# Second slabs split at other places, and fewer unread products, at the stage heads of a long fp32 kernel

## The chip, the cores and the metric

One core of one Trainium2 chip runs the whole program in one launch. The metric is the device time of one execution in microseconds (us). The engines are TensorE (PE, with its weight loads as PEld), VectorE (DVE), ScalarE (ACT), GpSimd (POOL) and SyncE (SP, which here only issues DMA).

## The reference, cut to what matters

Two small networks run one behind the other on 512 tokens of width 1024. Every part begins in the same way: a root-mean-square norm of the residual `h`, a gain and a shift, and then a matrix product with a large weight.

```
x = modulate(rms_norm(h, norm_g), shift, scale)      # over 1024 features
h = h + 0.5 * gate * (silu(x @ w_gate) * (x @ w_up)) @ w_out        # ffn, four times
h = h + gate * dilated_mixer(x, w_qkv, ...)          # x @ w_qkv is 1024 x 9216
shared = shared_kv(x, w_kv, ...)                      # 1024 x 768, then compression
h = h + gate * nsa_mixer(x, *shared, w_qg, ...)
h = h + hybrid_mixer(x, w_in, ...) ; h = h + peer_ffn(x, w_q, ...)
```

The parts in order are: ffn00, dilated attention (projection qkv, output projection awo), ffn01, shared kv (wkv), ffn10, sparse attention (projection wq, output projection bwo), ffn11, the mixer (win, wout), and the expert layer (peer).

## The kernel before, in words

**Slabs.** All large weights lie in DRAM as 331 slabs of 128 x 2048 fp32 (1 MB). A slab goes through two buffers in turn (slab number modulo 2). SP loads it into `raw` (`load_slab`, it waits for the semaphore `raw_free`). ScalarE rounds it into `w_hi` (`split_hi`, L104). VectorE makes the rest `w_lo = raw - w_hi` (`split_lo`, L112), and counts `raw_free` up. TensorE waits for that count (`slab_ready`) and computes each fp32 product as three products of rounded parts: hi x hi, hi x lo, lo x hi. `slab_used` tells ScalarE that a `w_hi` buffer may be overwritten. `FIRST[name]`, called `f`, is a stage's first slab; f+1 is what this text calls the second slab.

**The end of a stage.** Seven stages end with `norm_total` (ffn00, awo, ffn01, ffn10, bwo, ffn11, wout): TensorE sums the squares of the new `h` (matmuls with one column, L323), ScalarE takes the root (`norm_std`, L346), VectorE the reciprocal (`norm_rinv`, L359), and TensorE spreads it over all partitions (`norm_spread`, L366, four 128x128 matmuls, in the trace 8 records). Around it stand products that nobody reads (`unread_products`, L314): 7 ahead of the sums, 3 ahead of the spread, 3 behind it. In the six of these stages after ffn00, VectorE makes the low part of the next stage's second slab behind `norm_rinv`; its high part was made by ScalarE just before `norm_std`. Each stage is a block of its own: the engines meet at its end, GpSimd clears the stage's semaphores, and the next block begins.

**The head of a stage.** TensorE begins with `norm_start`, 5 unread products. The eight tiles of `h` (128x512) then go through three steps: VectorE scales tile t into a staging buffer (L392; `h` lies in SBUF, the spread reciprocal in PSUM), ScalarE rounds it into `x_hi` (`norm_high`, L374), VectorE subtracts into `x_lo` (L398; both inputs lie in SBUF). This is `norm_low`; the order on VectorE is scale 0, scale 1, low 0, scale 2, low 1, and so on, with two staging buffers, so that scale t+2 waits for low t. TensorE takes the tiles as they come with the first slab (`mm3_tile`: per tile 4 matmuls of 512 columns with `x_hi`, then, behind the wait for `x_lo`, 2 more; `mm3_tile_moving` in qkv and wq: 8 and 4 for a slab that holds only half of the contraction, tiles 0 to 3). It then needs the second slab.

**Exceptions.** In ffn00 (the first stage behind the start) the second slab is split amid the tiles, through the argument `between`: ScalarE behind tile 2, VectorE behind tile 4. In qkv both halves of the second slab are made behind all eight tiles, as the first work of the loop over groups. The slab loads, the order on each engine and the waits are all written out by hand; no scheduler moves anything.

Of the kernel before, what the change touches and what calls it, by code (L numbers as in the profile page):

```python
# [287 lines left out]
SUM_BANK = 7  # L288
# [28 lines left out]
def norm_total(k, pe, total, rb=SUM_BANK):  # L317
    x, w = k.xh[:, 0, 0:P], k.xl[:, 0, :]
    pe.wait_ge(k.n["h"], KT * k.norms + 2)
    unread_products(k, 0, x, w, 7)  # L320
    pe.wait_ge(k.n["summed"], KT * k.norms + KT - 1)
    for b in range(NB):
        last = k.nc.tensor.matmul(bank(k, SUM_BANK, 1, b), total[:, b * P:(b + 1) * P], k.ones[:, 0:1],  # L323
                                  start=b == 0, stop=b == NB - 1)
    last.then_inc(k.n["summed"], 1)
    unread_products(k, 0, x, w, 3)
    norm_spread(k, pe, rb, k.norms + 1)
    unread_products(k, 0, x, w, 3)

# [105 lines left out]
def stage_ffn(k, name, norm, gate, d=None, ada_base=None):  # L435
# [7 lines left out]
    with ExitStack() as ctx:  # L443
# [22 lines left out]

        if ada:
            @blk.gpsimd
            def _(gp):
                ada.load_c(gp, d)  # L470
                with gp.Fori(0, 3) as i:
                    for m in range(2 * KT):
                        ada.load(gp, d, i, m)
# [24 lines left out]
        def _(ve):  # L498
# [5 lines left out]
            def up(i, c, it):  # L504
# [12 lines left out]
                split_lo(k, i, f + c + 2)  # L517
            norm_low(k, ve, sil, norm[0], norm[1], SUM_BANK, between=None if f > 0 else lambda: split_lo(k, 0, f + 1))
            if ada:
                ve.wait_ge(ada.s["c"], 1)  # L520
# [17 lines left out]
            norm_rinv(k, ve)  # L538
            if f > 0:
                split_lo(k, 0, f + n_in + n_out + 1)  # L540

# [74 lines left out]
def stage_project_dilated(k, d, hf, norm, qkT, vt, vw, mask):  # L616
# [5 lines left out]
    with ExitStack() as ctx:  # L622
# [85 lines left out]
        def _(act):  # L708
            act.sem_inc(s["trc"], 4)
            if hf == 0:  # L710
                norm_high(k, act, rot, norm[1])
            with act.Fori(0, 3) as g:
                for c in range(3):
                    split_hi(k, 3 * g, f + 2 * c + 1)
                    if c > 0:
# [5 lines left out]
                    for r in range(NB if c < 2 else 0):  # L721
                        n = 8 * g + 4 * c + r
                        wait_proj(act, g, c, r)
                        nc.scalar.activation(sq[:], bank(k, r), ACT.Square).then_inc(s["sq"], 1)
                        act.wait_ge(s["var"], n + 1)
                        nc.scalar.activation(ss[:], ss[:], ACT.Sqrt).then_inc(s["std"], 1)

        @blk.vector
        def _(ve):
            V = nc.vector  # L730
            ve.sem_inc(s["freed"], 4)
            if hf == 0:
                norm_low(k, ve, rot, norm[0], norm[1], SUM_BANK, permuted=True)
            ve.wait_ge(s["const"], 32)
            with ve.Fori(0, 3) as g:
                for c in range(3):
                    split_lo(k, 3 * g, f + 2 * c + 1)
                    if c == 2:
# [15 lines left out]
                    for r in range(NB + 1):  # L754
# [16 lines left out]
                        if r > 0:  # L771
# [5 lines left out]
                            V.tensor_tensor(rot[:, r - 1, :], a[:], b[:], ALU.add).then_inc(s["rot"], 1)  # L777
                            ve.wait_ge(s["rot"], n)
    k.heads += hf == 0

# [193 lines left out]
def stage_out_projection(k, name, gate, permuted=False, attention=True, saved=False, lru=None, rb=SUM_BANK):  # L974
# [4 lines left out]
    with ExitStack() as ctx:  # L979
# [63 lines left out]
        def _(ve):  # L1043
# [38 lines left out]
            norm_rinv(k, ve)  # L1082
            split_lo(k, 0, f + 5)
    k.norms += 1
# [17 lines left out]
def stage_shared_kv(k, d, mod):  # L1102
# [6 lines left out]
    with ExitStack() as ctx:  # L1109
# [17 lines left out]
        def tok(c0, n):  # L1127
            return k.ps[:].rearrange("p (b n) -> p b n", b=8)[:, 0:NB, c0:c0 + n]
        k2 = k.ps[0:NC, 7 * T:7 * T + 2 * HD].rearrange("p (h d) -> p h d", h=2)

        @blk.sync
# [160 lines left out]
def stage_project_nsa(k, d, norm, qT, gates, rs, kk, kc, vz, vcb, qs, causal, mcmp):  # L1292
# [3 lines left out]
    with ExitStack() as ctx:  # L1296
# [155 lines left out]
        def _(ve):  # L1452
            V = nc.vector
            norm_low(k, ve, q[:, 0], norm[0], norm[1], SUM_BANK)
            ve.wait_ge(s["wgh"], 1)
# [463 lines left out]
def stage_mixer_in(k, d, norm, z, glu, acc, diag, xc, ls, consts, mx):  # L1919
# [3 lines left out]
    with ExitStack() as ctx:  # L1923
        sig = scratch(k, ctx, "mi_sig", [P, 4, T])
        s = signals(k, ctx, "mi_", ("read", "sig", "pad", "glu"))
        blk = ctx.enter_context(nc.Block(no_gpsimd_drain=True))

        @blk.sync
        def _(sp):
            two_step(sp, 8, lambda i, c: load_slab(k, sp, i, c), f + 2)  # L1930
            for dst, name in consts:
                sp.dma_start(dst[:], d[name]).then_inc(mx["const"], 16)
# [43 lines left out]
        def _(ve):  # L1976
            V = nc.vector
            V.memset(glu[:, :, 0:MARGIN], 0.0)
            V.memset(glu[:, :, MARGIN + T:], 0.0).then_inc(s["pad"], 1)
            norm_low(k, ve, sig, norm[0], norm[1], SUM_BANK)  # L1980
            split_lo(k, 0, f + 2)
            log_sigmoid(k, ve, ls, mx)
# [335 lines left out]
def stage_peer(k, d, norm, out):  # L2318
# [7 lines left out]
    with ExitStack() as ctx:  # L2326
# [134 lines left out]
        def _(gp):  # L2461
# [14 lines left out]
            def gather(count):  # L2476

                for n in range(asked[0], min(asked[0] + count, N_OPS)):
# [6 lines left out]
                    asked[0] = n + 1  # L2485

            gp.wait_ge(s["names"], HEADS)
            gather(WIDE)
# [284 lines left out]
        def _(ve):  # L2773
# [455 lines left out]
```

## Time and profile before

| what | value |
|---|---|
| median of 3 runs | 4014.19 us (4013.3 to 4015.83) |
| span of the profiled execution | 4013.5 us, 0.7 us under the median |
| granted TensorE clock, mean over the span | 0.985 of full |
| PE busy | 3869.2 us, 96% of the span |
| DVE, ACT, POOL busy | 2602.8, 1598.1, 556.3 us |

The span is from the first to the last instruction of one profiled execution. Starts in the rows below are us from its beginning. A matmul's row shows its start and a modelled length, which contains the pipeline: matmuls of 512 columns start 0.227 us apart at the full clock though each shows 0.39.

### The profile page before, as it was taken

The numbers are of one execution on the slowest core, as the hardware profiler recorded it, in microseconds if no ns is written. First come the engines' busy times: TensorE is split into PE (matmuls) and PEld (weight loads), VectorE is DVE, ScalarE is ACT, GpSimd is POOL, SyncE is SP. The second block draws the span as 40 slices with busy tenths as digits, with TensorE's granted clock in tenths as the row PEclk, the third lists the DMA queues.
The fourth block names the chain that finished last, engine by engine and source line by source line (L and its number), as shares of the span: only waits on it lengthen the run. The fifth ranks groups of instructions, "written<-read, shape, count | busy, mean of one in ns | idle before, by whom it ended". The sixth has DMA issues, their size and how long they took to land. (4 is left out here: it accounts for less than half of the span.)

```text
span 4013.5 us, 54684 instructions
## 1 busy us (share of the span) xinstructions
PE 3869.2 (96%) x19575; PEld 3241.7 (81%) x19575; DVE 2602.8 (65%) x4763; ACT 1598.1 (40%) x2237; POOL 556.3 (14%) x565
## 2 busy tenths in 40 slices
PE   7999999999999989998999999999999999999998
PEld 6888786887888878886668887668889999988886
DVE  6642776766663466427854324768998888687887
ACT  3222335335322232225863222543346666533333
POOL 1100000000110011000000000000015555233332
PEclk9999999999999989998999999989999999999999
DMA  7632321322662256323012222113349999899997
GB/s 285 228 130 94 135 98 45 112 89 79 221 224 95 109 178 226 131 89 93 1 64 95 94 100 89 64 42 117 118 170 342 350 351 348 308 353 353 352 357 271
DMA packets 140839, 702.11 MB, mean 175 GB/s; under 512 B 18791, under 2 KB 20166, under 8 KB 95182
## 3 DMA queue, kind: packets, MB, share of 16 engines
q1 hardware_dynamic: 66734, 424.29, 29.2%
q0 software_dynamic: 73952, 275.81, 19.1%
q8 instruction: 92, 1.51, 0.2%
q14 instruction: 61, 0.50, 0.0%
HBM read 637.06 MB, written 59.80 MB: 174 GB/s over the span
## 5 line engine op out<-in xcount | busy, mean ns | idle before, releaser
L112 DVE TENSOR_TENSOR w_lo<-raw,w_hi 128x2048 fp32r<-128x2048 f32 x331 | 758.5, 2292 | 700.1 <-ACT w_hi L104 697.9
L124 PE MATMUL ps<-x_hi,w_hi 128*128 128x512 f32 (+1 forms) x2768 | 1032.3, 373 | 20.4 <-DVE w_lo L112 16.0
L125 PE MATMUL ps<-x_lo,w_hi 128*128 128x512 f32 (+1 forms) x2768 | 1022.7, 369 | 0.0
L126 PE MATMUL ps<-x_hi,w_lo 128*128 128x512 f32 (+1 forms) x2768 | 1022.2, 369 | 0.0
L104 ACT ACTIVATE w_hi<-raw 128x2048 fp32r<-128x2048 f32 x331 | 632.5, 1911 | 650.0 <-PE ps L126 421.4
L124 PEld LDWEIGHTS ps<-x_hi,w_hi 128*128 128x128 f32 x2768 | 521.0, 188 | 94.6 <-issue 17.4
L125 PEld LDWEIGHTS ps<-x_lo,w_hi 128*128 128x128 f32 x2768 | 521.1, 188 | 68.3
L126 PEld LDWEIGHTS ps<-x_hi,w_lo 128*128 128x128 f32 x2768 | 520.7, 188 | 67.7
L2483 POOL DMA_INDIRECT ph_rows<-in_peer_u,ph_names x88 | 156.8, 1782 | 1201.5 <-DVE ph_names L2855 981.5
L2566 PE MATMUL ps<-w_hi,px_gh 128*128 128x512 f32 x768 | 299.0, 389 | 2.0 <-issue 1.6
L2566 PE MATMUL ps<-w_lo,px_gh 128*128 128x512 f32 x768 | 298.8, 389 | 0.0
L2566 PE MATMUL ps<-w_hi,px_gl 128*128 128x512 f32 x768 | 298.8, 389 | 0.0
L480 ACT ACTIVATE silu<-ps 128x512 f32<-128x512 f32 x88 | 52.6, 598 | 560.1 <-PE ps L126 559.0
L124 PE MATMUL ps<-hid_hi,w_hi 128*128 (+1 forms) x704 | 273.9, 389 | 0.0
L126 PE MATMUL ps<-hid_hi,w_lo 128*128 (+1 forms) x704 | 273.9, 389 | 0.0
L125 PE MATMUL ps<-hid_lo,w_hi 128*128 (+1 forms) x704 | 273.9, 389 | 0.0
L133 PE MATMUL ps<-w_hi,x_hi 128*128 128x512 f32 (+1 forms) x672 | 257.2, 383 | 7.1 <-DVE w_lo L112 4.8
L134 PE MATMUL ps<-w_lo,x_hi 128*128 128x512 f32 (+1 forms) x672 | 255.7, 380 | 0.0
L135 PE MATMUL ps<-w_hi,x_lo 128*128 128x512 f32 (+1 forms) x672 | 255.6, 380 | 0.0
L510 DVE TENSOR_TENSOR silu<-silu,ps 128x512 f32<-128x512 f32 x88 | 60.4, 687 | 285.9 <-ACT silu L480 285.9
L184 DVE SCALAR_TENSOR_TENSOR ada_ring<-ada_ring,ps 128x1024 f32<-128x1024 f32 x160 | 187.7, 1215 | 19.6 <-DMA ada_ring<-in_w_ada 13.5
L2566 PEld LDWEIGHTS ps<-w_hi,px_gh 128*128 128x128 f32 x768 | 144.2, 188 | 32.6 <-issue 1.9
(432 smaller groups left out, 5661.6 us busy)
## 6 DMA issues: line engine op xcount, KB each, us to landing
raw<-in_slabs SPq DMA_DIRECT2D x331, 1024.0 KB, 4.9
ada_ring<-in_w_ada POOLq DMA_DIRECT2D x160, 512.0 KB, 5.6
act_dram<-px_act SPq DMA_DIRECT2D x64, 384.0 KB, 6.6
gate_dram<-ps_g SPq DMA_DIRECT2D x12, 2048.0 KB, 11.6
px_g<-gate_dram POOLq DMA_DIRECT2D x32, 768.0 KB, 8.1
px_ai<-act_dram POOLq DMA_DIRECT2D x64, 384.0 KB, 6.5
h_dram<-h SPq DMA_DIRECT2D x2, 2048.0 KB
h<-h_dram SPq DMA_DIRECT2D x2, 2048.0 KB, 8.2
```

What stands on the lines that cost most here:

```text
L104: k.nc.scalar.activation(k.whi[:, c % 2, :], k.raw[:, c % 2, :], ACT.Copy).then_inc(k.hi_in, 1)
L112: nc.vector.tensor_tensor(k.wlo[:, c % 2, :], k.raw[:, c % 2, :], k.whi[:, c % 2, :].bitcast(F32), ALU.subtract).then_inc(k.raw_free, 1)
L124: mm(out, hi, rhs_hi, start=start, stop=False)
L125: mm(out, hi, rhs_lo, start=False, stop=False)
L126: return mm(out, lo, rhs_hi, start=False, stop=stop)
L133: mm(out, x_hi, hi, start=start, stop=False)
L134: mm(out, x_hi, lo, start=False, stop=False)
L135: return mm(out, x_lo, hi, start=False, stop=stop)
L184: ve.scalar_tensor_tensor(slot, slot, 1.0, self.c, ALU.mult, ALU.mult, accum_out=k.mod[:, bass.ds(16 * i + m + 8 * self.base, 1)]).then_in ...
L510: nc.vector.tensor_tensor(sil[:, c % 2, :], sil[:, c % 2, :], bank(k, 2 + c % 2), ALU.mult).then_inc(prod_ready, 1)
L2483: gp.indirect_dma_start(row_of(n), None, d["peer_u" if n < P else "peer_v"], bass.IndirectOffsetOnAxis(names[:, n % P:n % P + 1], 0)).then ...
L2566: last = nc.tensor.matmul(bank(k, 2 * r + dh), x, w[:, slot, at:at + T], start=first and half == 0 and n == 0, stop=final and half == 1 an ...
```

## The change

Six things are edited.

- `norm_total` loses the 3 unread products behind the spread. Its 7 and 3 others stay, and so do the 5 of `norm_start`.
- The stages ffn01, ffn10, ffn11 and the output projections lose the `split_lo` of the next stage's second slab behind `norm_rinv`. Its `split_hi` stays where it was.
- In five heads (ffn01, wkv, ffn11, win, peer) GpSimd makes that low part with the same tensor_tensor (`second_lo`). VectorE waits for it behind `norm_low` (`second_lo_done`), so that the count in `raw_free` stays in order. In ffn01 it stands behind GpSimd's load of the rows of c and ahead of its loads of `w_ada`.
- In wq VectorE makes it amid the tiles, behind low 4.
- In qkv both halves are moved amid the tiles: ScalarE behind tile 2, VectorE behind low 4. The first of the three groups is written out for both engines, and the loop runs over the other two.
- ffn10 behind wkv is as it was (wkv makes its second slab in its own tail).

```diff
+def second_lo(k, gp, f):
+    gp.wait_ge(k.hi_in, f + 2)
+    k.nc.gpsimd.tensor_tensor(k.wlo[:, (f + 1) % 2, :], k.raw[:, (f + 1) % 2, :], k.whi[:, (f + 1) % 2, :].bitcast(F32),
+                              ALU.subtract).then_inc(k.raw_free, 1)
+
+
+def second_lo_done(k, ve, f):
+    ve.wait_ge(k.raw_free, f + 4)
...
@@ norm_total
     unread_products(k, 0, x, w, 3)
     norm_spread(k, pe, rb, k.norms + 1)
-    unread_products(k, 0, x, w, 3)
@@ stage_ffn
-        if ada:
-            @blk.gpsimd
-            def _(gp):
+        by_gpsimd = name in ("ffn01", "ffn11")
+
+        @blk.gpsimd
+        def _(gp):
+            if ada:
                 ada.load_c(gp, d)
+            if by_gpsimd:
+                second_lo(k, gp, f)
+            if ada:
                 with gp.Fori(0, 3) as i:
...
             norm_low(k, ve, sil, norm[0], norm[1], SUM_BANK, between=None if f > 0 else lambda: split_lo(k, 0, f + 1))
+            if by_gpsimd:
+                second_lo_done(k, ve, f)
...
             norm_rinv(k, ve)
-            if f > 0:
-                split_lo(k, 0, f + n_in + n_out + 1)
@@ stage_project_dilated, scalar
+            def group(g, first=False):
                 for c in range(3):
-                    split_hi(k, 3 * g, f + 2 * c + 1)
+                    if not (first and c == 0):
+                        split_hi(k, 3 * g, f + 2 * c + 1)
...
+            if hf == 0:
+                norm_high(k, act, rot, norm[1], lambda: split_hi(k, 0, f + 1))
+                group(0, True)
+                with act.Fori(0, 2) as g:
+                    group(g + 1)
@@ stage_project_dilated, vector
-            if hf == 0:
-                norm_low(k, ve, rot, norm[0], norm[1], SUM_BANK, permuted=True)
...
+            if hf == 0:
+                norm_low(k, ve, rot, norm[0], norm[1], SUM_BANK, permuted=True, between=lambda: split_lo(k, 0, f + 1))
+            ve.wait_ge(s["const"], 32)
+            if hf == 0:
+                group(0, True)
+                with ve.Fori(0, 2) as g:
+                    group(g + 1)
@@ stage_out_projection
             norm_rinv(k, ve)
-            split_lo(k, 0, f + 5)
@@ stage_shared_kv (and in the same way stage_mixer_in and stage_peer)
+        @blk.gpsimd
+        def _(gp):
+            second_lo(k, gp, f)
...
             norm_low(k, ve, ct, mod[0], mod[1], SUM_BANK)
+            second_lo_done(k, ve, f)
@@ stage_project_nsa
-            norm_low(k, ve, q[:, 0], norm[0], norm[1], SUM_BANK)
+            norm_low(k, ve, q[:, 0], norm[0], norm[1], SUM_BANK, between=lambda: split_lo(k, 0, f + 1))
```

What this does to the order, at three places. First VectorE from the end of ffn01 into the head of wkv, before (line numbers of the kernel before; a branch row is where an engine leaves a block or enters one):

```order
L308 TENSOR_TENSOR ada_ring<-ada_ring,silu 128x512 x2
L359 RECIPROCAL norm_r<-norm_r 128x4
L112 TENSOR_TENSOR w_lo<-raw,w_hi 128x2048
L443 UNCONDITIONAL_BRANCH
L1227 UNCONDITIONAL_BRANCH
L392 SCALAR_TENSOR_TENSOR cmp_t<-h,gain,ps 128x512 x2
L398 SCALAR_TENSOR_TENSOR x_lo<-cmp_t,mod,x_hi 128x512
```

The same place on VectorE in the changed kernel, whose line numbers are some ten to forty higher:

```order
L318 TENSOR_TENSOR ada_ring<-ada_ring,silu 128x512 x2
L368 RECIPROCAL norm_r<-norm_r 128x4
L452 UNCONDITIONAL_BRANCH
L1261 UNCONDITIONAL_BRANCH
L401 SCALAR_TENSOR_TENSOR cmp_t<-h,gain,ps 128x512 x2
L407 SCALAR_TENSOR_TENSOR x_lo<-cmp_t,mod,x_hi 128x512
```

And GpSimd at that place in the changed kernel (it had no work in wkv before; the ISA rows are the clears of ffn01's semaphores):

```order
L452 UNCONDITIONAL_BRANCH
L71 ISA x9
L1161 UNCONDITIONAL_BRANCH
L118 TENSOR_TENSOR w_lo<-raw,w_hi 128x2048
L1139 UNCONDITIONAL_BRANCH
```

The low part has left VectorE's end of ffn01 and stands on GpSimd, behind the meeting of the engines and nine clears, beside VectorE's first tiles.

The third place is VectorE in the head of qkv, before, from low 3 on:

```order
L398 SCALAR_TENSOR_TENSOR x_lo<-dp_rot,mod,x_hi 128x512
L392 SCALAR_TENSOR_TENSOR dp_rot<-h,gain,ps 128x512
L398 SCALAR_TENSOR_TENSOR x_lo<-dp_rot,mod,x_hi 128x512
L392 SCALAR_TENSOR_TENSOR dp_rot<-h,gain,ps 128x512
L398 SCALAR_TENSOR_TENSOR x_lo<-dp_rot,mod,x_hi 128x512
L392 SCALAR_TENSOR_TENSOR dp_rot<-h,gain,ps 128x512
L398 SCALAR_TENSOR_TENSOR x_lo<-dp_rot,mod,x_hi 128x512 x2
L735 UNCONDITIONAL_BRANCH
L735 ISA
L112 TENSOR_TENSOR w_lo<-raw,w_hi 128x2048
```

and in the changed kernel:

```order
L407 SCALAR_TENSOR_TENSOR x_lo<-dp_rot,mod,x_hi 128x512
L401 SCALAR_TENSOR_TENSOR dp_rot<-h,gain,ps 128x512
L407 SCALAR_TENSOR_TENSOR x_lo<-dp_rot,mod,x_hi 128x512
L112 TENSOR_TENSOR w_lo<-raw,w_hi 128x2048
L401 SCALAR_TENSOR_TENSOR dp_rot<-h,gain,ps 128x512
L407 SCALAR_TENSOR_TENSOR x_lo<-dp_rot,mod,x_hi 128x512
L401 SCALAR_TENSOR_TENSOR dp_rot<-h,gain,ps 128x512
L407 SCALAR_TENSOR_TENSOR x_lo<-dp_rot,mod,x_hi 128x512 x2
```

The second slab's low part now stands ahead of the last two scalings and the last three lows; wq gets the same order.

## Rows read from the trace of the kernel before

**Rows 1.** The page's costliest groups: line, busy us, mean ns, idle before, releaser

```profile
L112 DVE TENSOR_TENSOR w_lo<-raw,w_hi 128x2048 fp32r<-128x2048 f32 x331 | 758.5, 2292 | 700.1 <-ACT w_hi L104 697.9
```

**Rows 2.** Timeline of PE, end of ffn01 and head of wkv: start us, us

```profile
1380.02 1.08 PE L366 MATMUL ps<-ident,norm_r 128*128 128x128 f32 x8
1380.86 0.95 PE L314 MATMUL ps<-x_lo,x_hi 128*128 128x512 f32 x3
1382.46 1.39 PE L314 MATMUL ps<-w_hi 128*128 128x512 f32 x5 [0.65 <-PEq L443]
1384.12 0.47 PE L413 MATMUL ps<-x_hi,w_hi 128*128 128x512 f32 x1 [0.27 <-ACT x_hi L374]
```

**Rows 3.** Timeline of DVE at the same place

```profile
1379.81 2.26 DVE L112 TENSOR_TENSOR w_lo<-raw,w_hi 128x2048 fp32r<-128x2048 f32 x1
...
1384.00 0.75 DVE L398 SCALAR_TENSOR_TENSOR x_lo<-cmp_t,mod,x_hi 128x512 fp32r<-128x512 f32 x1
...
1385.46 0.75 DVE L398 SCALAR_TENSOR_TENSOR x_lo<-cmp_t,mod,x_hi 128x512 fp32r<-128x512 f32 x1
```

**Rows 4.** Timeline of PE, end of awo and head of ffn01

```profile
1010.21 1.91 PE L366 MATMUL ps<-ident,norm_r 128*128 128x128 f32 x8
...
1013.51 1.38 PE L314 MATMUL ps<-w_hi 128*128 128x512 f32 x5 [0.41 <-PEq L979]
```

**Rows 5.** Timeline of PE in qkv, first slab's end and second slab's begin

```profile
424.97 1.07 PE L431 MATMUL ps<-w_hi,x_lo 128*128 128x512 f32 x4
430.82 0.80 PE L133 MATMUL ps<-w_hi,x_hi 128*128 128x512 f32 x1 [4.78 <-DVE w_lo L112]
```

**Rows 6.** Windows in qkv: stretch, its us, busy us (count), granted clock

```profile
430.80:435.90 5.10, 5.08 (x12) 4.03 (x13) 2.90 (x4) 0.00 (x0) 0.00 (x0) 0.52 0.70 238
436.00:441.00 5.00, 5.00 (x24) 4.12 (x23) 3.19 (x8) 1.62 (x4) 0.00 (x0) 1.00 0.41 172
```

**Rows 7.** Timeline of DVE in qkv, from low 4 on

```profile
422.18 0.73 DVE L398 SCALAR_TENSOR_TENSOR x_lo<-dp_rot,mod,x_hi 128x512 fp32r<-128x512 f32 x1
422.95 1.12 DVE L392 SCALAR_TENSOR_TENSOR dp_rot<-h,gain,ps 128x512 f32<-128x512 f32 x1
...
425.80 1.63 DVE L398 SCALAR_TENSOR_TENSOR x_lo<-dp_rot,mod,x_hi 128x512 fp32r<-128x512 f32 x2
428.47 2.29 DVE L112 TENSOR_TENSOR w_lo<-raw,w_hi 128x2048 fp32r<-128x2048 f32 x1 [1.05 <-ACT w_hi L104]
```

**Rows 8.** Timeline of DVE and of PE in qkv, end of the third slab

```profile
453.34 2.29 DVE L112 TENSOR_TENSOR w_lo<-raw,w_hi 128x2048 fp32r<-128x2048 f32 x1
...
455.02 1.91 PE L695 MATMUL ps<-ident,dp_rot 128*128 128x128 f32 x16
```

**Rows 9.** Timelines of POOL and of DVE, two places in the sparse attention

```profile
1861.82 3.24 POOL L1349 CAST nsa_q<-nsa_qT 64x1024 fp32r<-64x1024 f32 x3 [44.12 <-ACT nsa_qT L1411]
...
1864.70 2.51 DVE L112 TENSOR_TENSOR w_lo<-raw,w_hi 128x2048 fp32r<-128x2048 f32 x1 [14.83 <-ACT w_hi L104]
...
1986.73 1.04 POOL L1557 CAST nsa_q<-nsa_qT 64x1024 fp32r<-64x1024 f32 x1 [5.16 <-PE ps L1570]
...
1986.70 0.69 DVE L1730 CUSTOM_DVE_ANT_0 na_sm<-ps,nsa_causal 128x512 f32<-128x512 f32 x1
...
1987.44 0.35 DVE L1736 SCALAR_TENSOR_TENSOR na_ng<-na_mx,nsa_rs 128x4 f32<-128x4 f32 x1
```

**Rows 10.** Source L1736, all of it: ns min/median/max

```profile
L1736 DVE SCALAR_TENSOR_TENSOR na_ng<-na_mx,nsa_rs x32: 164/166/351, 1885.2 to 2050.1; 128x4 f32<-128x4 f32 x32
```

**Rows 11.** Timelines of POOL and of PE or DVE, heads of ffn01 and wq

```profile
1015.10 1.89 POOL L174 DMA_DIRECT2D ada_ring<-in_w_ada  x3 [0.22 <-issue]
...
1015.33 0.75 DVE L398 SCALAR_TENSOR_TENSOR x_lo<-silu,mod,x_hi 128x512 fp32r<-128x512 f32 x1
...
1815.78 1.40 PE L314 MATMUL ps<-w_hi 128*128 128x512 f32 x5 [0.41 <-PEq L443]
...
1816.33 0.14 POOL L1342 MEMSET nq_kcp<- 64x64 f32 x1 [185.66 <-POOLq L443]
```

More of the change, by code:

```diff
@@ L709, in _ @@
             act.sem_inc(s["trc"], 4)
-            if hf == 0:
-                norm_high(k, act, rot, norm[1])
-            with act.Fori(0, 3) as g:
+            def group(g, first=False):
                 for c in range(3):
-                    split_hi(k, 3 * g, f + 2 * c + 1)
+                    if not (first and c == 0):
+                        split_hi(k, 3 * g, f + 2 * c + 1)
                     if c > 0:
@@ L726, in _ @@
                         nc.scalar.activation(ss[:], ss[:], ACT.Sqrt).then_inc(s["std"], 1)
+            if hf == 0:
[3 more added lines that the diff above has]
+                    group(g + 1)
+            else:
+                with act.Fori(0, 3) as g:
+                    group(g)
         @blk.vector
@@ L731, in _, with group @@
             ve.sem_inc(s["freed"], 4)
-            if hf == 0:
-                norm_low(k, ve, rot, norm[0], norm[1], SUM_BANK, permuted=True)
-            ve.wait_ge(s["const"], 32)
-            with ve.Fori(0, 3) as g:
+            def group(g, first=False):
                 for c in range(3):
-                    split_lo(k, 3 * g, f + 2 * c + 1)
+                    if not (first and c == 0):
+                        split_lo(k, 3 * g, f + 2 * c + 1)
                     if c == 2:
@@ L778, in _ @@
                             ve.wait_ge(s["rot"], n)
+            if hf == 0:
[5 more added lines that the diff above has]
+                    group(g + 1)
+            else:
+                with ve.Fori(0, 3) as g:
+                    group(g)
     k.heads += hf == 0
@@ L1926, in stage_mixer_in, with _ @@
         blk = ctx.enter_context(nc.Block(no_gpsimd_drain=True))
+        @blk.gpsimd
+        def _(gp):
+            second_lo(k, gp, f)
         @blk.sync
@@ L1980, in _ @@
             norm_low(k, ve, sig, norm[0], norm[1], SUM_BANK)
+            second_lo_done(k, ve, f)
             split_lo(k, 0, f + 2)
@@ L2485, in gather @@
                     asked[0] = n + 1
+            second_lo(k, gp, f)
             gp.wait_ge(s["names"], HEADS)
@@ L2913, in _ @@
             norm_low(k, ve, norm_ring, norm[0], norm[1], 5)
+            second_lo_done(k, ve, f)
             ve.wait_ge(s["const"], 48)
```

## The prediction, as it was put on record

> **What bounds the kernel now.** TensorE is busy for 96% of the span, so a change is worth what it takes from, or adds to, TensorE's path; I read the timeline of each engine at the places that the diff touches, and there asked which engine comes last. Three things are to be seen.
>
> First, the end of a stage. In ffn01 the spread's 8 records begin at 1380.02 and end at 1381.10, the 3 unread products behind it end at 1381.81 [rows 2], and VectorE's low part of the second slab ends at 1382.07 [rows 3]. TensorE's next instruction is at 1382.46, 0.39 behind VectorE, the later of the two. In awo the spread ends at 1012.12, its products run longer, and the next block begins at 1013.51, 0.41 behind TensorE's last product [rows 4]. So the meeting of the engines takes 0.4 us from whoever ends last, and the unread products and the low part both end about 0.9 to 1.0 us later than the spread, which is the last thing that anyone needs.
>
> Second, the head of qkv. TensorE is done with the first slab at 426.04, and then stands still for 4.78 us, until the second slab's low part, begun at 428.47 behind all tiles, is there [rows 5, 7]. Behind that wait the clock is low: in 430.80 to 435.90 the granted clock is 0.52, and 12 matmuls take what some 22 take at the full clock [rows 6]. Matmuls of 512 columns start (1.07 - 0.39) / 3 = 0.227 us apart at full clock [rows 5], so the 12 cost 5.1 - 2.7 = 2.4 us more.
>
> Third, the pace of the other heads. Low 0 in wkv begins at 1384.00, 1.54 us behind the block's first instruction, low 1 at 1385.46 [rows 3]: a tile in 1.46 us, while TensorE's 6 matmuls for it take 1.36. These heads are bound by VectorE, and whatever stops VectorE there moves everything behind it, since TensorE goes from the head into slabs that it is busy with without a gap.
>
> **The change, part by part.**
>
> *The end of seven stages.* Without the 3 products and without the low part, the spread is last, and the next block begins 0.4 us behind it. At the full clock, ffn01: 1381.10 + 0.40 = 1381.50 in place of 1382.46, so -0.96. At half the clock, awo: 1012.12 + 0.41 = 1012.53 in place of 1013.51, so -0.98. Both edits are needed for it: where only the products go, VectorE's low part is last in ffn01. The five others have the same instructions; one of them has somewhat shorter products, so I take 0.95 for each: 7 x 0.95 = **-6.7 us**. The reciprocal and ScalarE's root are ahead of the spread and don't count.
>
> *qkv.* VectorE's low part goes in at 422.95, behind low 4, takes 2.2, and is there at 425.2, ahead of TensorE at 426.0. (ScalarE's half behind tile 2 costs nothing: it has one instruction a tile where VectorE has two, 1.12 + 0.73 us [rows 7], and waits between them.) What is late then is the tiles: lows 6 and 7, which began at 425.80 as a pair that ended at 427.43 [rows 7], end at 429.6. The second slab needs tiles 4 to 7; each takes 3 matmuls, 0.68 us, for the first bank, so this bank is done at 429.6 + 0.7 = 430.3, against 430.82 + 5.1 = 435.9 before: -5.6. A second wait comes later: the fourth slab's low part was ready at 455.6, TensorE at 455.02 + 1.9 = 456.9 [rows 8], 1.3 us of slack. VectorE comes to it with the 2.2 us that were put into its head, so 2.2 - 1.3 = 0.9 could be lost there; as it no longer waits for the slow first bank before it goes on, I take half of that, 0.4: **-5.2 us**. The first group written out instead of looped costs code, which I cost at nothing, since the tiles cover its loading.
>
> *wq.* Its second slab was already there. The new order puts 2.2 us of VectorE ahead of low 5. TensorE takes 12 x 0.227 = 2.7 us for each of tiles 0 to 3 and VectorE 1.46. Counted from the block's start with the first tile's times of rows 2 and 3, low 5 ends at 1.54 + 0.75 + 5 x 1.46 + 2.2 = 11.8, and TensorE wants it at 1.66 + 10.9 + 0.7 = 13.2; low 7 ends at 14.1 and is wanted at 14.6. Hidden: 0; with the cover gone at most 2.2.
>
> *GpSimd in five heads.* The trace has no tensor_tensor on GpSimd. Its nearest row is the cast: 3 of 1024 elements a partition in 3.24 us, 1.05 each, with one input [rows 9]. The new instruction has 2048 elements and two inputs, so between 2.1 us (as fast as the cast for each element) and 4.2 (as fast for each element read). I take 4.2, since nothing shows that GpSimd reads two at once. The Trainium skill (GPSIMD Engine Reference, "Performance versus the Vector engine") gives 4497 ns for a tensor_tensor add on 2048 fp32 elements; the sum below would be 1.5 us larger by it. No run here shows that yet.
>
> If nothing else happened this would be hidden, as TensorE wants the second slab only 11 us behind its first tile. But look at what VectorE does beside a cast. Its low part at 1864.70 took 2.51 us in place of 2.29 (the mean of 331 [rows 1]); it began while the casts ran, up to 1865.06 [rows 9], and 2.29 counted back from its end is 1864.92. The 4-element scalar_tensor_tensor at 1987.44, two inputs in SBUF, took 0.35 us where the median is 0.166 [rows 9, 10]: it began to work at 1987.62, and the cast ended at 1987.77. So both stood still until 0.14 to 0.15 us ahead of the cast's recorded end. The custom instruction at 1986.70 reads PSUM and SBUF, ran under the same cast, and took its 0.69. A VectorE instruction with two SBUF inputs waits for the end of the GpSimd instruction; one that reads PSUM does not. The Trainium skill (SBUF — State Buffer, "SBUF: two separate sides") says the same of the port pair that the two engines share: whichever starts first has it for the whole instruction. By that rule, the trace agrees; if the pair were shared by turns, the sum would come out as the first rival below.
>
> Applied here: low t has two SBUF inputs, scale t has PSUM. GpSimd begins 0.55 us behind TensorE's first instruction (wq: 1816.33 against 1815.78 [rows 11]), while VectorE scales tiles 0 and 1. Low 0 would begin at 1.54, but waits until 0.55 + 4.2 - 0.14 = 4.6: 3.05 us late, and scale 2 waits for low 0, so the whole head is late by that. Four heads: 12.2. In ffn01 the load of c is ahead; the instruction behind it began at 1015.10, so GpSimd's part ends at 1019.16 and low 0 waits from 1015.33 [rows 11]: 3.8. Sum: **+16.0 us**. Behind VectorE's own wait (`second_lo_done`) stand the stage's further works, but it comes some 11 us into the head and costs nothing. In ffn01 the loads of `w_ada` go out 4 us later, and land before the first sum of them, which itself is 3.8 later.
>
> *The clock in these heads.* TensorE, with 5 unread products and 4 matmuls of tile 0 behind it, then stands still for about 3 us in each. Behind the 4.78 us in qkv the price was 2.4 [rows 6]; behind none it is 0. As VectorE paces these heads, some of it hides. I take half, 1.2 x 5 = **+6.0 us**.
>
> Sum: -6.7 - 5.2 + 16.0 + 6.0 = +10.1 us. On the profiled execution's 4013.5 that is 4023.6, on the median (0.7 above it) 4024.3, which is 0.25% slower. A difference under 0.2%, 8 us, is about what a measurement of this kernel can't tell from none.
>
> **The rivals.**
>
> *GpSimd doesn't stop VectorE* (the other side). The port is had by turns, or the new instruction gives it up between pieces; then its 4.2 us lie beside 11 us of tiles and only the first two terms are left: 4014.2 - 11.9 = 4002.3, faster. For it: the rows show the stop only at the last 0.2 us of a cast, and no VectorE instruction that met a GpSimd tensor_tensor. Against it: both stops end at the same distance from the end of the cast. It decides when the head's loss, with its clock, is under 11.9 / 5 = 2.4 us each. 0.2.
>
> *The stop is real but shorter.* GpSimd makes two elements as fast as one: 2.1 us; low 0 waits for 0.95 (1.7 in ffn01), 5.5 in sum, and little of the clock is lost: 4014.2 - 11.9 + 5.5 + 2 = 4010, no change. Or the wait is as forecast and the clock stays up: 4014.2 - 11.9 + 16.0 = 4018.3, no change either. 0.25 together.
>
> *The tiles' scaling is stopped too* (scale 1 reads a tile from SBUF): 0.7 us more in each head, and the whole price of the clock, 2.4, each: 4024.3 + 3.5 + 6 = 4034. 0.05.
>
> *Forecast*: the wait of about 3 us in five heads, with a part of the clock, 4019 to 4031. 0.5.
>
> **How the numbers follow.** The forecast case holds 0.5 and gives 4024.3. Its own range is 4019 to 4031. The range must reach down to the first rival, which holds 0.2, so 4002 to 4033; left out are the last rival's upper half and a gain beyond 11.9. Faster by over 0.2% (under 4006.2): 0.18, the first rival less those of its outcomes in which the clock takes some back. Slower by over 0.2% (over 4022.2): the forecast case above that line, 0.42, the last rival, 0.05, and a little of the second: 0.5. Within: 0.32.
>
> **What the changed kernel's profile would show.** The row of 8 spread matmuls is followed by the 5 products of the next block 0.4 us behind its end, at all seven places; qkv has no wait of TensorE for `w_lo` over 1.5 us in its head, and granted clock 1 in its second slab. A row POOL TENSOR_TENSOR `w_lo`, 5 of them, 4.2 us each (2 or 6 would move the sum by -11 or +9). Low 0 in the five heads begins 4 to 5 us behind the block's first instruction or shows some 4 us in place of 0.75, and TensorE waits there for `x_lo`. If low 0 keeps its 0.75 us and its place while GpSimd runs, the forecast is wrong and the first rival right. It would be wrong too if the barrier had another last engine than TensorE and VectorE, for then the first term is gone and the loss is 6.7 us larger.

## The result: 8.8 us slower

| | before | changed |
|---|---|---|
| median, runs on the same chips | 4015.4 us (21 runs) | 4024.16 us (21 runs, 4019.41 to 4028.79) |
| span of the profiled execution | 4013.5 us | 4020.0 us (its own time 4021.74) |
| granted clock over the span | 0.985 | 0.984 |

The ratio is 1.0021 (its 95% interval, given in brackets here and below, is [1.0015, 1.0027]), so the change costs 6.0 to 10.8 us. The forecast was +10.1 us and 4024.3. One of the 21 executions of the kernel before took 12000.2 us; without it the median is 4015.35, and the ratio leaves it out. The profiled execution of the changed kernel lies 2.4 us under its median, which matters for the clock's term below.

The changed kernel's lines are named as in the order rows: the spread is L375, unread products L324, scale L401, low L407, the tile's matmuls L422, L423 and (behind the wait for the low part) L426.

GpSimd's new instruction, source L118, all of it (ns min/median/max):

```profile
L118 POOL TENSOR_TENSOR w_lo<-raw,w_hi x5: 4540/4554/4558, 1006.1 to 2725.2; 128x2048 fp32r<-128x2048 f32 x5
```

The end of ffn01 and the head of wkv, the place of [rows 2, 3]. Timeline of PE (start us, us):

```profile
1375.99 0.96 PE L324 MATMUL ps<-x_lo,x_hi 128*128 128x512 f32 x3
1376.78 1.07 PE L375 MATMUL ps<-ident,norm_r 128*128 128x128 f32 x8
1378.29 1.38 PE L324 MATMUL ps<-w_hi 128*128 128x512 f32 x5 [0.44 <-PEq L452]
1379.94 0.47 PE L422 MATMUL ps<-x_hi,w_hi 128*128 128x512 f32 x1 [0.27 <-ACT x_hi L383]
...
1380.71 0.40 PE L423 MATMUL ps<-x_hi,w_lo 128*128 128x512 f32 x1
1384.02 0.88 PE L426 MATMUL ps<-x_lo,w_hi 128*128 128x512 f32 x2 [2.91 <-DVE x_lo L407]
1384.70 0.63 PE L422 MATMUL ps<-x_hi,w_hi 128*128 128x512 f32 x1
1385.13 0.63 PE L423 MATMUL ps<-x_hi,w_lo 128*128 128x512 f32 x1
```

Timelines of DVE and of POOL there:

```profile
1378.29 1.41 DVE L401 SCALAR_TENSOR_TENSOR cmp_t<-h,gain,ps 128x512 f32<-128x512 f32 x2 [1.65 <-PEq L452]
1379.83 4.13 DVE L407 SCALAR_TENSOR_TENSOR x_lo<-cmp_t,mod,x_hi 128x512 fp32r<-128x512 f32 x1
1384.00 0.75 DVE L401 SCALAR_TENSOR_TENSOR cmp_t<-h,gain,ps 128x512 f32<-128x512 f32 x1
1384.66 0.75 DVE L407 SCALAR_TENSOR_TENSOR x_lo<-cmp_t,mod,x_hi 128x512 fp32r<-128x512 f32 x1
...
1378.87 4.55 POOL L118 TENSOR_TENSOR w_lo<-raw,w_hi 128x2048 fp32r<-128x2048 f32 x1 [183.45 <-POOLq L452]
```

Read them together. The next block begins 0.44 us behind the spread (1376.78 + 1.07 = 1377.85): the gain at the end is there. GpSimd starts while VectorE scales tiles 0 and 1. Both scalings keep their pace under it (1.41 us for the two, as in the kernels without GpSimd's work), which answers the rival that had the scaling stopped too. But low 0 shows 4.13 us in place of 0.75. It ends at 1383.96; 0.75 counted back is 1383.21, and GpSimd's row ends at 1383.42. So low 0 stood still until 0.21 us ahead of GpSimd's recorded end. Counted in the same way, the distance is 0.2 us in ffn01 and ffn11 as well, and 0.13 us in win and in peer, where a low takes 0.69 us. TensorE waits 2.91 us for `x_lo`, and its next matmuls start 0.43 us apart in place of 0.23: half the clock.

The longest low 0 of each head is the maximum in the rows of source L407 (those of ffn01, wkv, win and peer here; ffn11's is 3.76):

```profile
L407 DVE SCALAR_TENSOR_TENSOR x_lo<-silu,mod,x_hi x32: 744/747/4748, 41.6 to 2128.4; 128x512 fp32r<-128x512 f32 x32
...
L407 DVE SCALAR_TENSOR_TENSOR x_lo<-cmp_t,mod,x_hi x8: 746/747/4133, 1379.8 to 1392.8; 128x512 fp32r<-128x512 f32 x8
L407 DVE SCALAR_TENSOR_TENSOR x_lo<-nq_q,mod,x_hi x8: 744/747/752, 1816.7 to 1828.4; 128x512 fp32r<-128x512 f32 x8
L407 DVE SCALAR_TENSOR_TENSOR x_lo<-mi_sig,x_hi x8: 684/686/3898, 2487.5 to 2499.8; 128x512 fp32r<-128x512 f32 x8
L407 DVE SCALAR_TENSOR_TENSOR x_lo<-px_act,x_hi x8: 684/686/3952, 2726.4 to 2738.8; 128x512 fp32r<-128x512 f32 x8
```

Over the usual 0.75 or 0.69 these are 4.00 + 3.38 + 3.01 + 3.21 + 3.26 = 16.9 us. In wq (`nq_q`), where GpSimd has no such work, no low is long: the control is in the same kernel. TensorE waits for low 0 for 3.54 us in ffn01, 2.91 in wkv, 2.54 in ffn11, 2.67 in win and 2.74 in peer.

In qkv, timeline of PE at the place of [rows 5], and windows behind it (stretch, its us, busy us (count), granted clock) against [rows 6]:

```profile
423.89 1.07 PE L440 MATMUL ps<-w_hi,x_lo 128*128 128x512 f32 x4
424.80 0.39 PE L143 MATMUL ps<-w_hi,x_hi 128*128 128x512 f32 x1
...
427.68 0.50 PE L143 MATMUL ps<-w_hi,x_hi 128*128 128x512 f32 x1 [0.86 <-DVE x_lo L407]
```

```profile
425.00:431.00 6.00, 4.93 (x20) 3.18 (x19) 5.52 (x9) 3.85 (x4) 0.00 (x0) 1.00 0.48 187
431.00:436.00 5.00, 5.00 (x24) 4.14 (x23) 4.59 (x10) 1.50 (x4) 0.00 (x0) 1.00 0.52 193
```

The 4.78 us of standing still is gone, the second slab follows the first without a gap, two waits for tiles of 1.1 us in sum have come, and the clock stays at 1. From ffn00's reciprocal to awo's (408.68 to 1009.44 before, 408.5 to 1002.84 now) 6.4 us are won, 0.9 of them at ffn00's end, so 5.5 in qkv. One execution of each doesn't give this closely: in the seven other kernels that have both edits (1, 2 and 5 to 9 below) the same stretch is 4.6 to 7.8 us shorter than before. In 5 the granted clock was 0.53 from 407 to 418 us, at ffn00's end and the begin of qkv's head.

### The profile page after: what moved, and what is told of

Its sections match the earlier page's. It is cut to its first block and busy times, and to the rows that moved or that the text cites. A ratio compares the mean times of both kernels' runs of the same rounds, so it can differ in the third digit from the quotient of the medians.

```text
span 4020.0 us, 54570 instructions
## 1 busy us (share of the span) xinstructions
PE 3866.5 (96%) x19554; PEld 3239.4 (81%) x19554; DVE 2608.6 (65%) x4758; ACT 1597.2 (40%) x2237; POOL 584.1 (15%) x570
## 5 line engine op out<-in xcount | busy, mean ns | idle before, releaser
L112 DVE TENSOR_TENSOR w_lo<-raw,w_hi 128x2048 fp32r<-128x2048 f32 x326 | 747.4, 2293 | 697.7 <-ACT w_hi L104 695.7
L134 PEld LDWEIGHTS ps<-x_hi,w_hi 128*128 128x128 f32 x2768 | 521.5, 188 | 94.6 <-issue 16.9
```

The costliest lines, as they stand in the source:

```text
L134: mm(out, hi, rhs_hi, start=start, stop=False)
```

## The experiments

The rival theory kept to the end was that VectorE is not stopped by GpSimd as such, but that something else at the heads makes low 0 late (the block's start, the new order, the clock). Theory A of the recorded expectations is that a GpSimd instruction which reads SBUF holds VectorE's; their theory B is that the missing unread products let the clock fall, and that this is what the change pays. All ratios are against the kernel before on the same chip.

**1. VectorE makes it amid the tiles.** The changed kernel; in the five heads GpSimd does nothing, and VectorE makes the low part behind low 4, as in wq.

```diff
-            norm_low(k, ve, ct, mod[0], mod[1], SUM_BANK)
+            norm_low(k, ve, ct, mod[0], mod[1], SUM_BANK, between=lambda: split_lo(k, 0, f + 1))
...
 def second_lo(k, gp, f):
-    gp.wait_ge(...); k.nc.gpsimd.tensor_tensor(...)
+    pass
```

> The changed kernel, but in the five heads VectorE makes the second slab's low part amid its tiles (behind low 4), and GpSimd makes none. Theory A (a GpSimd instruction that reads SBUF holds VectorE's instructions with two SBUF inputs until it ends, 16.9 us of late heads in sum, and the rest is clock): low 0 takes 0.75 us again in all five heads; what replaces the loss is 2.2 us of VectorE ahead of low 5, some 2.0 of it seen by TensorE, 10 in sum, so about 4015.4 - 6.7 - 5.4 + 10 = 4013, no change within 0.2%. Theory B (the unread products that were taken out had kept the clock up, and their loss is what the change pays): as slow as the changed kernel less little, over 4020, with more stretches at half clock in the heads.

Measured: 4013.14 us (11 runs; before 4014.73), ratio 0.9995 [0.9985, 1.0004]. Timeline of DVE in wkv's head:

```profile
1377.07 0.75 DVE L405 SCALAR_TENSOR_TENSOR x_lo<-cmp_t,mod,x_hi 128x512 fp32r<-128x512 f32 x1
...
1382.86 0.75 DVE L405 SCALAR_TENSOR_TENSOR x_lo<-cmp_t,mod,x_hi 128x512 fp32r<-128x512 f32 x1
1383.52 2.29 DVE L112 TENSOR_TENSOR w_lo<-raw,w_hi 128x2048 fp32r<-128x2048 f32 x1
1385.72 0.74 DVE L399 SCALAR_TENSOR_TENSOR cmp_t<-h,gain,ps 128x512 f32<-128x512 f32 x1
```

Low 0 has its 0.75 us again. The five times 2.2 us on VectorE, which paces these heads, eat what the ends and qkv give: 11.8 us less the 1.6 measured is 10.2, or 2.0 a head. So the low part costs about 2 us in such a head when VectorE makes it there, and some 3.4 (16.9 / 5) when GpSimd does.

**2. VectorE makes it in the tail.** The changed kernel with the five low parts back behind the reciprocal, and so the meeting waits for them again.

```diff
             norm_rinv(k, ve)
+            split_lo(k, 0, f + 5)
```

> The changed kernel, but the low part of the five heads is back behind the reciprocal on VectorE, as before; no unread products behind the spread; qkv and wq as in the changed kernel. Theory A: the low part ends 0.97 us behind the spread and is last at the meeting, so the first term is worth nothing at the four heads at full clock and little elsewhere; left are qkv's 5.4, ffn00's end 1.0, and wq's 0.9: 4015.4 - 7.3 = 4008, faster by 0.18%. Theory B: some 4015 or more, for the products are gone here as well.

Measured: 4008.34 us (11 runs), 0.9983 [0.9974, 0.9992]. Timeline of PE, then of DVE, end of ffn01:

```profile
1374.94 1.09 PE L373 MATMUL ps<-ident,norm_r 128*128 128x128 f32 x8
1377.38 1.40 PE L322 MATMUL ps<-w_hi 128*128 128x512 f32 x5 [1.36 <-PEq L450]
```

```profile
1374.73 2.26 DVE L112 TENSOR_TENSOR w_lo<-raw,w_hi 128x2048 fp32r<-128x2048 f32 x1
1377.38 1.41 DVE L399 SCALAR_TENSOR_TENSOR cmp_t<-h,gain,ps 128x512 f32<-128x512 f32 x2 [0.39 <-PEq L450]
```

TensorE stands still for 1.36 us, VectorE for 0.39: the meeting goes by the later of the two. Without the low part's move, taking out the products wins nothing at this end. The 4008 of theory A is met; theory B wanted 4015 or more.

**3. GpSimd alone.** The kernel before, with only the five low parts given to GpSimd; unread products, qkv and wq as before.

```diff
+        def _(gp):
+            second_lo(k, gp, f)
...
             norm_rinv(k, ve)
-            split_lo(k, 0, f + 5)
```

> The kernel before, and of the change only GpSimd's low part in the five heads (gone from VectorE's tail there); the 3 unread products stay, qkv and wq as before. Theory A: low 0 is held for 3.0 to 4.0 us in each, 16.9 in sum, the clock 2 to 4, and 0.3 back at each meeting where VectorE was last: 4015.4 + 18 = 4033, slower by 0.45%. Theory B: the products are there, so the clock stays up and the price is under 10: below 4025.

Measured: 4035.25 us (5 runs), 1.0045 [1.0031, 1.0059]: 18.1 us slower by the ratio [12.4, 23.7], 20.5 by the two medians. Low 0 takes 4.76, 4.14, 3.75, 3.89 and 3.94 us in the five heads, and GpSimd's row is the same 4.55 us. The stops sum to 16.9 again, and 0.24 comes back at each of the four meetings where VectorE was last, 1.0 in sum; what is left for the clock is 2.2 us by the ratio and 4.6 by the medians, which five runs don't tell apart. This term alone is more than the whole loss. Windows behind the waits in ffn01, wkv, ffn11 and win:

```profile
1018.00:1024.00 6.00, 5.71 (x18) 4.56 (x19) 5.86 (x9) 2.78 (x4) 1.23 (x3) 0.72 0.83 309
1391.00:1397.00 6.00, 5.80 (x19) 4.64 (x20) 5.82 (x10) 2.87 (x4) 0.00 (x0) 0.72 1.00 401
2127.00:2133.00 6.00, 5.64 (x18) 4.48 (x19) 5.86 (x9) 2.71 (x4) 0.00 (x0) 0.72 0.44 175
2499.00:2505.00 6.00, 4.97 (x15) 3.94 (x16) 5.86 (x9) 1.94 (x4) 0.42 (x1) 0.72 0.47 176
```

The granted clock fell behind the wait in four heads of five (it is 1.00 in peer), though all the unread products of the kernel before are there. So these products don't keep the clock up against such a wait, which theory B needed, and the time is 10 us above its 4025.

**4. qkv alone.** The kernel before, with `stage_project_dilated` of the changed one.

```diff
-                norm_low(k, ve, rot, norm[0], norm[1], SUM_BANK, permuted=True)
+                norm_low(k, ve, rot, norm[0], norm[1], SUM_BANK, permuted=True, between=lambda: split_lo(k, 0, f + 1))
```

> The kernel before, and of the change only qkv's second slab amid the tiles. Both theories: TensorE's wait of 4.8 us there and the half clock behind it are gone, 4015.4 - 5.4 = 4010, faster by 0.13%. If the saved time came back in the groups behind, the time would be 4013 or more.

Measured: 4008.85 us (11 runs), 0.9984 [0.9975, 0.9993]: 6.4 us faster [2.8, 10.0], which holds the forecast's 5.2 and the 5.5 of the traces. Waits of PE in qkv's head, 418 to 440 us:

```profile
PE ps L133 <- DVE x_lo L398: 1.1, 2, 0.9
```

**5. Two halves on VectorE.** No GpSimd. Half of the columns behind the reciprocal, where 1.2 us fit beside the spread, the other half behind low 7, where TensorE has the first slab still to do.

```diff
+def half_lo(k, f, part):
+    nc, slot, cols = k.nc, (f + 1) % 2, slice(part * SLAB // 2, (part + 1) * SLAB // 2)
...
             norm_rinv(k, ve)
+            half_lo(k, f + 4, 0)
...
 def second_lo_done(k, ve, f):
-    ve.wait_ge(k.raw_free, f + 4)
+    half_lo(k, f, 1)
```

> No GpSimd. VectorE makes the second slab's low part of the five heads in two halves of 1024 columns, 1.2 us each: one behind the reciprocal, where it ends ahead of the spread, and one behind low 7, where TensorE needs 1.1 us for the first slab's last products anyway. All else as in the changed kernel. Theory A: all of the first term, all of qkv's, and nothing lost in the heads but some 0.1 each: 4015.4 - 6.7 - 5.4 = 4003, faster by 0.3%. Theory B (products gone, clock down): 4008 or more.

Measured: 4005.79 us (11 runs; before 4016.41), 0.9974 [0.9965, 0.9983]: 10.4 us faster than before [6.8, 14.1]. Its median and its ratio are the lowest here, but the intervals of kernels 2, 4, 6, 7 and 8 overlap its own. Timelines at the end of ffn01, of PE, and of DVE on into the head of wkv:

```profile
1374.90 1.08 PE L381 MATMUL ps<-ident,norm_r 128*128 128x128 f32 x8
1376.42 1.39 PE L330 MATMUL ps<-w_hi 128*128 128x512 f32 x5 [0.44 <-PEq L458]
```

```profile
1374.69 1.20 DVE L119 TENSOR_TENSOR w_lo<-raw,w_hi 128x1024 fp32r<-128x1024 f32 x1
...
1386.64 1.63 DVE L413 SCALAR_TENSOR_TENSOR x_lo<-cmp_t,mod,x_hi 128x512 fp32r<-128x512 f32 x2
1388.19 1.22 DVE L119 TENSOR_TENSOR w_lo<-raw,w_hi 128x1024 fp32r<-128x1024 f32 x1
```

The first half ends at 1375.89, the spread at 1375.98, and the meeting follows the spread. So the terms "ends" and "qkv" (11.9 forecast, inside the interval) can be kept together without GpSimd. In its trace no matmul of the five heads waits for a low part, and the weight loads wait 1.0 us in all for the halves.

**6. GpSimd with half.** GpSimd makes 1024 columns in the head, VectorE the others in the tail.

```diff
+    slot, cols = (f + 1) % 2, slice(SLAB // 2, SLAB)
+    k.nc.gpsimd.tensor_tensor(k.wlo[:, slot, cols], k.raw[:, slot, cols], ...)
```

> The changed kernel, but GpSimd makes 1024 of the 2048 columns and VectorE the others behind the reciprocal. Theory A: GpSimd's instruction takes 2.3 us in place of 4.55, low 0 is held for 0.9 to 1.0 us in four heads and 1.7 in ffn01, 5.4 in sum, and TensorE's wait is too short to cost much clock: 4015.4 - 12.1 + 5.4 + 1 = 4010. If a price per instruction, not its length, held VectorE, low 0 would be as late as in the changed kernel, 4020.

Measured: 4008.48 us (11 runs), 0.9981 [0.9972, 0.9990]. Timelines of POOL and DVE in wkv's head:

```profile
1373.88 2.40 POOL L125 TENSOR_TENSOR w_lo<-raw,w_hi 128x1024 fp32r<-128x1024 f32 x1 [183.45 <-POOLq L459]
...
1374.84 1.98 DVE L414 SCALAR_TENSOR_TENSOR x_lo<-cmp_t,mod,x_hi 128x512 fp32r<-128x512 f32 x1
```

Half the columns, half of GpSimd's time (2.40), and low 0's surplus goes from 3.38 to 1.23 us: its end moves with GpSimd's, again 0.21 us ahead (1376.07 against 1376.28). The stop is as long as the GpSimd instruction lasts, less what lies ahead of low 0. Over the five heads the surplus is 6.1 us in place of 16.9.

**7 and 8. Writes only, and one read.** VectorE makes the whole low part in the tail. GpSimd's instruction in the head becomes one of about the same length that nothing reads: a memset of the second slab's free `raw` buffer (7), or a copy of four tiles of `h` into it (8).

```diff
+    k.nc.gpsimd.memset(spare, 0.0).then_inc(k.n["extra"], 1)                                # 7
+    k.nc.gpsimd.tensor_copy(spare, k.h[:, 0:4, :].rearrange("p k t -> p (k t)")).then_inc(k.n["extra"], 1)   # 8
```

> A probe: VectorE makes the whole low part behind the reciprocal, and counts it free behind low 7; in the head GpSimd only fills the free raw buffer with zeros (a memset of 2048 columns, some 1.9 us by the row of one with 1024 in 0.95), and reads no SBUF. Theory A as the port rule has it (only an instruction that reads SBUF holds VectorE): low 0 takes its 0.75 us beside it. If any GpSimd instruction holds VectorE, low 0 of wkv ends 0.55 + 1.9 - 0.14 + 0.75 = 3.1 us behind the block's start in place of 2.3, 1.5 us long. Time 4008 against 4011.

> The same probe, but GpSimd copies 2048 columns of h into the free raw buffer: one input, read from SBUF, 2.1 us by the cast's row. Theory A: low 0 is held until 0.14 us ahead of its end, so 1.5 to 1.7 us long in place of 0.75 in wkv, and later by 0.8 us; 1 in each head: 4008 + 5 = 4013. If only two inputs on both engines collide, low 0 keeps 0.75 and the time is 4008.

Measured: 4007.75 us (8 runs), 0.9977 [0.9966, 0.9987], and 4010.03 us (10 runs), 0.9983 [0.9974, 0.9993]; the times don't tell the two apart (2.4 us by the ratios, where 5 were expected), the rows do. Timelines of POOL and DVE in wkv's head, memset first:

```profile
1373.71 1.81 POOL L124 MEMSET raw<- 128x2048 f32 x1 [184.32 <-POOLq L459]
...
1374.71 0.75 DVE L414 SCALAR_TENSOR_TENSOR x_lo<-cmp_t,mod,x_hi 128x512 fp32r<-128x512 f32 x1
```

```profile
1377.67 1.89 POOL L124 COPY raw<-h 128x2048 f32<-128x2048 f32 x1 [184.34 <-POOLq L459]
...
1378.64 1.47 DVE L414 SCALAR_TENSOR_TENSOR x_lo<-cmp_t,mod,x_hi 128x512 fp32r<-128x512 f32 x1
```

Under the memset, which ran until 1375.52, low 0 keeps its 0.75 us. Under the copy of nearly the same length it takes 1.47, and so began to work at 1379.36, 0.20 us ahead of the copy's end (1379.56). It is so in all five heads: beside the memset low 0 takes at most 0.75 us (0.69 in win and peer), beside the copy 2.01, 1.47, 1.08, 1.21 and 1.27. That falsifies "something else at the heads": start, place and length are the same, and only GpSimd's reading of SBUF differs. The Trainium skill (SBUF — State Buffer, "Who interferes with whom") says that a DVE instruction with two SBUF inputs contends with a GpSimd instruction that reads SBUF and not with one that only writes it; by that rule, these two rows agree.

**9. Products in the gap.** The changed kernel, with 12 unread products on TensorE at tile 0 of the five heads, ahead of its wait for low 0.

```diff
+    if t == 0 and k.heads in PADS:
+        unread_products(k, PADS.pop(k.heads), k.whi[:, slot, 0:P], k.whi[:, slot, 0:T], 12)
     norm_tile(k, pe, t)
```

> The changed kernel, with 12 more unread products (half of a tile's width of weights, 512 columns each) on TensorE at tile 0 of the five heads with GpSimd, between the 4 matmuls that need only the high part and the wait for the low part (4 in the peer head's place, the same everywhere: 12 each). They take 2.7 us at the full clock and lie inside a wait of some 3.5 us, so by themselves they cost nothing. What the clock costs in the changed kernel is, by my sum of intervals, 1.7 us in the profiled execution and some 4 by the medians. If that cost is TensorE's standing still in these heads, the time is 2 to 4 us under the changed kernel's, 4020 to 4022, the granted clock behind the gap in ffn01 and wkv is 1.0, and the starts behind it are at the full pace. If VectorE paces the heads anyway and hides the slow matmuls, the time stays within 1 us of the changed kernel's 4024. If the products run at half the clock (5.4 us in a gap of 3.5) it is 2 to 5 us slower than that.

Measured: 4019.9 us (11 runs; before 4014.75), 1.0011 [1.0002, 1.0020], so 4.0 us less over the kernel before than the changed kernel's 1.0021; but the two intervals overlap. The profiled execution is the fastest of the 11, 4.2 us under their median. Timeline of PE in wkv's head:

```profile
1378.53 2.90 PE L324 MATMUL ps<-w_hi 128*128 128x512 f32 x12
1381.66 0.74 PE L428 MATMUL ps<-x_lo,w_hi 128*128 128x512 f32 x2 [0.23 <-DVE x_lo L407]
1382.24 0.39 PE L422 MATMUL ps<-x_hi,w_hi 128*128 128x512 f32 x1
1382.46 0.40 PE L423 MATMUL ps<-x_hi,w_lo 128*128 128x512 f32 x1
```

Windows in the heads of ffn01 and wkv, first of this kernel, then of the changed one (columns as above; the clock is the third number from the end):

```profile
1010.00:1016.00 6.00, 5.56 (x23) 4.19 (x24) 5.86 (x9) 2.63 (x4) 1.39 (x3) 1.00 0.81 297
1382.00:1388.00 6.00, 6.00 (x26) 4.38 (x25) 5.86 (x9) 2.90 (x4) 0.00 (x0) 1.00 0.99 399
```

```profile
1010.00:1016.00 6.00, 4.70 (x11) 3.71 (x12) 5.86 (x8) 2.17 (x3) 2.24 (x4) 0.52 0.78 273
1382.00:1388.00 6.00, 3.98 (x11) 3.12 (x11) 5.89 (x7) 1.77 (x3) 1.42 (x1) 0.72 1.00 403
2118.00:2124.00 6.00, 4.32 (x18) 3.15 (x18) 5.86 (x7) 2.11 (x3) 1.08 (x1) 1.00 0.60 218
```

Low 0 is as long as before (4.2 us here), and yet the clock behind the wait is 1.00 where it was 0.52 and 0.72. In this execution the stop stays and its price in clock is gone. How much that is can be read from the reciprocal at the end of one stage to the next one's. In ffn01 it is 372.12 us (1001.92 to 1374.04) against 373.62 in the changed kernel (1002.84 to 1376.46), so 1.5 us. In wkv, from the reciprocal to the first work of VectorE behind the tiles (`cmp_win`), it is 19.60 us (1374.04 to 1393.64) against 20.62 (1376.46 to 1397.08), so 1.0. In the other three heads, where the clock had not fallen, nothing is won. The two profiled executions are 6.1 us apart; the other 3.6 lie in stretches with the same instructions in both, 1.3 of it at ffn00's end. So 2.5 us are shown at the place where the products stand; that the whole 4.0 of the ratios is theirs isn't shown.

**10. Fewer products alone.** The kernel before without the 3 products behind the spread.

```diff
     norm_spread(k, pe, rb, k.norms + 1)
-    unread_products(k, 0, x, w, 3)
```

> The kernel before, with only the 3 unread products behind the spread taken out at seven ends; the low part stays behind the reciprocal on VectorE. The forecast said that both edits are needed for the 6.7 us. By the timelines of before, VectorE's low part ends 0.97 us behind the spread in ffn01, ffn10, ffn11 and wout, where nothing is won; in awo and bwo it ends 0.3 and 0.45 us ahead of the spread, and ffn00 has none, so there the products are last and 0.97, 0.97 and 0.85 us are won: 2.8 us, so 4011.4, a ratio of 0.9993. If the products are what holds the end everywhere, it is 6.7 us, 4007.5. If they hold up the clock for the next head, it is not faster than before, and the first matmuls of the next heads run at the half clock.

Measured: 4013.19 us (11 runs), 0.9995 [0.9986, 1.0004]: 1.6 us by the medians. The interval holds the expected 2.8 (0.9993) and also no gain at all; it leaves out 6.7 (0.9983). (The stages are named wrongly in one place of the expectation: the end with 0.45 us of lead is ffn10's, and bwo belongs to those where nothing is won.) In its trace TensorE stands still for 1.36 us at the end of ffn01 and VectorE's low part is last, as in kernel 2.

## Why the prediction was right

*The ends of seven stages, -6.7.* Right in kind, a little large in size. From the reciprocal to the next block's first product ffn01 takes 1.83 us now (1376.46 to 1378.29) and took 2.75, so 0.92. bwo gives 0.91, wout 0.90, ffn10 0.85 (counted in the same way), which makes 6.3 for seven; ffn00 gives 0.92. The profiled execution has 2.2 at awo and nothing at ffn11 instead, since the spread ran at the other clock there (1.08 us in place of 1.91 at awo, 1.98 in place of 1.08 at ffn11). That both edits are needed is shown by kernels 2 and 10; that the term is worth it when the low part doesn't come back elsewhere, by kernel 5.

*qkv, -5.2.* The traces give 5.5, kernel 4 alone 6.4 [2.8, 10.0]. The first bank waits for the tiles as the working said: 0.21 us for low 5, 0.86 for low 6, and 0.1 for low 7, and the last low ends 16.7 us behind the block's first product (428.51 against 411.82), as in the working (429.6 against 412.90).

*wq, 0.* From ffn10's reciprocal to bwo's it is 300.9 us before (1811.72 to 2112.58) and 300.4 after (1811.97 to 2112.32); the end of ffn10 gave 0.85, so wq and what follows it lost 0.35, which is within what one execution differs from another here (kernels 6 and 9 take 2.1 and 2.2 us less than before over the same stretch).

*GpSimd's stop, +16.0.* 16.9 by the rows. The instruction takes 4.55 us where 4.2 was worked out from the cast. The Trainium skill (GPSIMD Engine Reference, "Performance versus the Vector engine") gives 4497 ns for a tensor_tensor add on as many elements; this trace is 0.06 us above it. By its length alone the sum would have been 1.75 us larger than forecast. The working was off the other way in where GpSimd starts: it had GpSimd begin 0.99 us ahead of low 0 in four heads, and that was so in wkv (0.96), but it was 1.34, 1.21 and 1.15 in ffn11, win and peer, and 0.35 in ffn01 where it had 0.23. What lies ahead of low 0 stops nothing, so 0.8 of the 1.75 fell away. The stop ends 0.2 us ahead of the recorded end in three heads and 0.13 in two, where the working had 0.14. That it is a stop by GpSimd's reading, as long as its instruction, is shown by kernels 6, 7 and 8. Only those instructions were tried on GpSimd.

*The clock, +6.0.* The mis-sized term. The other terms now make -6.3 - 5.5 + 16.9 = +5.1. By the medians 8.8 - 5.1 = 3.7 are left, and by the two profiled executions 6.5 - 5.1 = 1.4. Kernel 9 takes 2.5 away by its rows and 4.0 by the ratios. So the term is some 1.5 to 4 us, not 6. "Half of 2.4 in each of five" was wrong in its form: the clock doesn't fall a little in each head, but falls or doesn't. In the changed kernel's profiled execution it fell in two heads of five (0.52 in ffn01, 0.72 in wkv, 1.00 in ffn11 and the two others), at 1.5 and 1.0 us each; in kernel 3's it fell in four, with a wait of the same length in wkv (2.91 us in both). That the fall belongs to the stop is seen in the kernels that have none: from 5 to 14 us behind the reciprocal the granted clock is 1.00 in all five heads of before and of kernels 1, 2, 4, 5 and 7.

Two errors of opposite sign (0.9 too little, about 2.3 too much), with 0.4 and 0.3 in the small terms, left a sum 1.3 us off the measured 8.8. The clock's part is what the other terms leave of the 8.8, so this account closes by construction; its weight rests on kernels 3 and 9. The median was met more closely than the terms deserve, and that is luck: the kernel before measured 1.2 us higher here than in the runs that the forecast started from. What decided the sign was the port, on two casts' last 0.2 us; the first rival, which had VectorE go on beside GpSimd, is out by every one of the five low 0 rows.

What stays open: why the clock falls behind such a wait in one head and not in the next, and why awo's end ran at the full clock after the change and at half before, and ffn11's the other way. For the latter the traces of all twelve kernels speak for chance: the spread at awo's end took 1.91 us in five of them and 1.08 or 1.09 in seven, and kernels 2 and 7, which do the same work up to there, are on different sides.

## What to carry to other kernels

- Before work goes from VectorE to GpSimd, look at what VectorE does beside it. If those instructions read two operands from SBUF, GpSimd's time is VectorE's time from where the two meet: 4.55 us there in place of 2.26 is a loss, however idle GpSimd is.
- Where engines meet at a block's end, give each what fits beside the last of them. Here half an instruction (1.20 us) fits beside the spread and a whole one (2.26) doesn't, and the other half goes where the pacing engine is through with what others wait for. The gain over leaving it whole in the tail (kernel 2) is 3.6 us by the ratios, with intervals that overlap.
- A wait that can't be removed needn't also cost the clock: with unread products in it the clock behind it stayed at 1.00 in all five heads of one execution, and 2.5 us came back in the two heads where it had fallen.

## What the runs showed that was not expected

- GpSimd's memset of 2048 fp32 elements a partition took 1.81 us and held VectorE not at all, its copy of as many took 1.89 and held it, its subtraction of as many took 4.55. How much of the difference is the second input and how much the operation was not separated.
- The changed kernel's 21 runs are spread over 9.4 us, the 11 of the kernel with products in the gap over 8.8. It is not these waits that spread them: kernels 2 and 5, which have no such wait, are spread over 8.7 and 8.3 us, and kernel 1, which has none either, over 5.0. No run here shows the cause.
